# The last two weight pieces in plain float32 and a later start of the layer norm's chain, in a two-branch encoder layer on eight cores

## What was changed

Two edits. `channel_tiles` 0 is put at the second piece of the third `ma` chunk (step 243) in place of the sixth of the second (231), and with it, by the plan's arithmetic, the whole chain: `channel_sum` 0 to 246, `centre` 247, `ln_square` 249, `channel_tiles` 1 to 252, `channel_sum` 1 to 255, `ln_root` 256, `ln_scale` 258, `ln_silu` 260, `conv_branch` 265, `conv_high` 266 (behind `merge_gate` ma 3), `conv_low` 267. No other stage has another step.

The last two pieces, 336 and 337 (`out` 3, 6 and 7), are no longer split. TensorE multiplies `w_raw` as it landed, in plain float32, with a float32 copy `mg_f` of the last four tiles of `merged`, which ScalarE makes from the same PSUM bank as `mg_hi`, once `mg_lo` of these tiles has been made. A piece then is two matmuls in place of six. `USED` counts the pieces that TensorE uses, `SPLIT` those that are split.

```diff
@@ make_plan
-    n = where["chunk", "ma", 1, 5]
+    n = where["chunk", "ma", 2, 1]
     at("dve", n, "channel_tiles", 0)
@@ after the plan
-SPLIT = {}
+UNSPLIT = (len(STREAM) - 2, len(STREAM) - 1)
+USED, SPLIT = {}, {}
 for _n, _u in enumerate(STREAM):
     if _u[0] not in RAW_ONLY:
-        SPLIT[_n] = len(SPLIT)
+        USED[_n] = len(USED)
+        if _n not in UNSPLIT:
+            SPLIT[_n] = len(SPLIT)
@@ multiplied
-    return SPLIT[n] + 1
+    return USED[n] + 1
@@ build
+        mg_f = sb("mg_f", [P, HC, OWN])
@@ ScalarE, merged_high
                     act.activation(mg_hi[:, HC * j:HC * (j + 1)].rearrange("p j q -> p (j q)"), ps[:, B_SC + j % 2, 0:HC * OWN], ACT.Copy).then_inc(mg_hi_ready, 1)
+                    if j == KT // HC - 1:
+                        act.wait_ge(mg_lo_ready, j + 1)
+                        act.activation(mg_f[:].rearrange("p j q -> p (j q)"), ps[:, B_SC + j % 2, 0:HC * OWN], ACT.Copy).then_inc(mg_f_ready, 1)
@@ TensorE, piece
-                pe.wait_ge(lo_ready, SPLIT[n] + 1)
+                if n in SPLIT:
+                    pe.wait_ge(lo_ready, SPLIT[n] + 1)
+                else:
+                    pe.wait_ge(*slot_landed(n))
+                    pe.wait_ge(mg_f_ready, 1)
@@ TensorE, out
-                        for m, (x, w) in enumerate(frames_first(n, (mg_hi, mg_lo))):
-                            mm = pe.matmul(ps[0:OWN, B_F + j % 2], x[:, k], w[:, CW * kk:CW * (kk + 1)],
-                                           start=(k == 0 and m == 0), stop=(k == KT - 1 and m == 2))
+                        if n in SPLIT:
+                            for m, (x, w) in enumerate(frames_first(n, (mg_hi, mg_lo))):
+                                mm = pe.matmul(ps[0:OWN, B_F + j % 2], x[:, k], w[:, CW * kk:CW * (kk + 1)],
+                                               start=(k == 0 and m == 0), stop=(k == KT - 1 and m == 2))
+                        else:
+                            mm = pe.matmul(ps[0:OWN, B_F + j % 2], mg_f[:, k - KT + HC], w_raw[:, n % RING, CW * kk:CW * (kk + 1)],
+                                           start=False, stop=(k == KT - 1))
...
-                if n in SPLIT:
+                if n in USED:
                     piece(n)
```

More of the change, by code:

```diff
@@ L531, in build @@
         yb_hi_ready, yb_lo_ready = sem("yb_hi_ready"), sem("yb_lo_ready")
+        mg_f_ready = sem("mg_f_ready")
         m_evac, mg_ready, mg_turned, mg_hi_ready, mg_lo_ready, y_mult, y_ready = (
```

## The program it belongs to

```python
mod = jnp.einsum('bd,de->be', jax.nn.silu(c), w_ada) + b_ada
shift, scale, gate = jnp.split(mod, 3, axis=-1)
h = _rmsnorm(x, norm_g) * (1 + scale[:, None]) + shift[:, None]
z = jnp.einsum('btd,de->bte', h, w_in)
q, k, v, f_logit, g_a, glu_in, g_b, m_a, m_b = jnp.split(z, _split_points(), axis=-1)
...   # forgetting attention -> attn, for the prompt or for the sample
y_a = attn * jax.nn.silu(g_a)
ga_lin, ga_gate = jnp.split(glu_in, 2, axis=-1)
u = ga_lin * jax.nn.sigmoid(ga_gate)
cv, new_buf = _depthwise_causal(u, buf0, conv_w, conv_b)
cv = jax.nn.silu(_layernorm(cv, ln_g, ln_b))
y_b = cv * jax.nn.silu(g_b)
p_a = jnp.einsum('btc,cd->btd', y_a, w_oa)
p_b = jnp.einsum('btc,cd->btd', y_b, w_ob)
merged = jax.nn.sigmoid(m_a) * p_a + jax.nn.sigmoid(m_b) * p_b
out = jnp.einsum('btd,de->bte', merged, w_out)
x = x + gate[:, None] * out
```

## Where the time went without the edit

| | |
|---|---|
| median of 3 runs | 638.08 us (637.81 to 664.14) |
| the profiled execution | 639.1 us; span of its slowest core (core 1) 637.4 us |
| spans of the 8 cores | 630.1 to 637.4 us |
| TensorE matmul | busy 593.2 us, 93% of the span |
| VectorE | 473.8 us, 74% |
| ScalarE | 369.2 us, 58% |
| GpSimd | 184.5 us, 29% |
| DMA | 192.53 MB, mean 302 GB/s, 95.1% of 16 engines' span |

### One profiled run, no edit

One profiled execution on the slowest core, in us unless ns is written; L12 is line 12 of the kernel. 1 busy time (PEld: TensorE's weight loads), 2 busy tenths in 40 slices (PEclk: granted clock), 3 DMA queues, 4 the chain that ended last, 5 costly groups with the idle time before them and its releaser, 6 DMA issues.

```text
span 637.4 us, 8524 instructions; the slowest of 8 cores (630.1 to 637.4 us)
## 1 busy us (share of the span) xinstructions
PE 593.2 (93%) x3146; PEld 398.9 (63%) x3146; DVE 473.8 (74%) x498; ACT 369.2 (58%) x467; POOL 184.5 (29%) x147
## 2 busy tenths in 40 slices
PE   6469899999999999999999999999989999899986
PEld 4137666668576777776777777765555565556553
DVE  3523333347688777789999987977977887999786
ACT  5423333337666746474755637667658976676663
POOL 2000000000000000099999909999920002000000
PEclk9769999999999999999999999999989999799999
DMA  8999999999999999999999999979979999999991
GB/s 240 315 339 318 323 321 333 321 323 333 324 291 303 274 325 290 330 279 324 274 309 302 313 301 302 296 244 273 323 231 314 339 339 310 326 345 314 342 317 63
DMA packets 56937, 192.53 MB, mean 302 GB/s; under 512 B 9966, under 2 KB 10350, under 8 KB 56383
## 3 DMA queue, kind: packets, MB, share of 16 engines
q1 hardware_dynamic: 56896, 191.99, 95.1%
HBM read 190.62 MB, written 1.34 MB: 301 GB/s over the span
## 4 chain that ended last, share of the span: by engine, by line
PE 52%; DMA 24%; POOL 13%; DVE 5%; ACT 3%; SPq 2%; issue 1%; POOLq 0%; ACTq 0%; DVEq 0%
DMA w_raw<-in_w 20%; PE ps L1481 19%; PE ps L1462 11%; POOL acc L695 7%; POOL taps L689 6%; PE ps L1498 5%; PE ps L1292 5%; DVE w_lo L929 2%; DMA x_t<-in_x 2%; PE ps L1511 2%; PE ps L1399 2%; PE ps L1418 2%; PE ps L1263 2%; ACT w_hi L719 2%; DMA past_k<-in_past_k 1%
## 5 line engine op out<-in xcount | busy, mean ns | idle before, releaser
L929 DVE TENSOR_TENSOR w_lo<-w_raw,w_hi 128x1024 fp32r<-128x1024 f32 (+1 forms) x242 | 320.7, 1354 | 72.5 <-ACT w_hi L719 71.8
L719 ACT ACTIVATE w_hi<-w_raw 128x1024 fp32r<-128x1024 f32 (+1 forms) x242 | 248.1, 1048 | 131.2 <-DMA w_raw<-in_w 86.9
L689 POOL TENSOR_TENSOR taps<-ext,conv_w 128x296 f32<-128x296 f32 x62 | 80.4, 1298 | 285.0 <-DVE ext L1100 280.5
L1481 PE MATMUL ps<-w_hi,h_hi 128*74 128x512 f32 (+1 forms) x288 | 116.3, 404 | 2.6 <-DVE w_lo L929 2.5
L1481 PE MATMUL ps<-w_lo,h_hi 128*74 128x512 f32 (+1 forms) x288 | 113.6, 394 | 0.0
L1481 PE MATMUL ps<-w_hi,h_lo 128*74 128x512 f32 (+1 forms) x288 | 113.3, 393 | 0.0
L695 POOL TENSOR_TENSOR acc<-taps,acc 128x296 f32<-128x296 f32 x58 | 93.7, 1616 | 0.0
L1481 PEld LDWEIGHTS ps<-w_hi,h_hi 128*74 128x74 f32 (+1 forms) x288 | 43.1, 150 | 29.1 <-DVE w_lo L929 8.5
L1481 PEld LDWEIGHTS ps<-w_lo,h_hi 128*74 128x74 f32 (+1 forms) x288 | 43.0, 149 | 23.8 <-issue 0.5
L1462 PE MATMUL ps<-h_hi,w_hi 128*128 128x512 f32 x144 | 56.6, 393 | 0.0
L1462 PE MATMUL ps<-h_hi,w_lo 128*128 128x512 f32 x144 | 56.2, 390 | 0.0
(11 more groups left out here) (193 smaller groups left out, 749.0 us busy)
## 6 DMA issues: line engine op xcount, KB each, us to landing
w_raw<-in_w SPq DMA_DIRECT2D x322, 512.0 KB, 9.1
w_raw<-in_w_kv SPq DMA_DIRECT2D x16, 448.0 KB, 10.9
past_v<-in_past_v SPq DMA_DIRECT2D x8, 576.0 KB, 6.6
x_t<-in_x SPq DMA_DIRECT2D x4, 1024.0 KB, 11.0
past_k<-in_past_k SPq DMA_DIRECT2D x8, 512.0 KB, 8.3
x_own<-in_x_own SPq DMA_DIRECT2D x4, 128.0 KB
out_y<-y_out SPq DMA_DIRECT2D x4, 128.0 KB
ext<-in_state SPq DMA_DIRECT2D x1, 416.0 KB, 11.4
```

What stands on the lines that cost most here:

```text
L689: pool.tensor_tensor(taps[:, w % 2], ext[:, four, w:w + OWN], conv_w[:, four, w:w + 1].broadcast_to([P, HC, OWN]), ALU.mult).then_inc(conv ...
L719: act.activation(w_hi[:, s % PARTS, 0:w], w_raw[:, n % RING, 0:w], ACT.Copy).then_inc(hi_ready, 1)
L929: dve.tensor_tensor(w_lo[:, n % RING, 0:w], w_raw[:, n % RING, 0:w], w_hi[:, s % PARTS, 0:w].bitcast(F32), ALU.subtract).then_inc(lo_ready, 1)
L1481: mm = pe.matmul(ps[0:WIN - first, chunk_bank(name, c)], x[:, k, first:WIN], w[:, CW * kk:CW * (kk + 1)], start=(k == 0 and m == 0), stop= ...
```

## On the chip

New time over old: 0.9948, so faster.

The changed kernel takes 635.02 us (median of 11 runs); the kernel before, run beside it, 638.57 us. The ratio is 0.9948, with a 95% interval of 0.9934 to 0.9963: 3.3 us less (2.4 to 4.2), within 2% of before. The ratio leaves out the executions in the slower state (651.78 us here, 664.14 before), so it is not quite the quotient of the two medians. The forecast was 634.3 us, in a range of 632.0 to 637.2.

A forecast was written before the change was run, and what follows sets the result against it. It took the DMA loads to bound the kernel. The removed wait (-4.5 us) and the plain pieces (+0.7) made -3.8, from 638.08 to 634.3 us, other costs lying under TensorE's cover; the range was 632.0 to 637.2 us.

The forecast's parts named there:

- The bound: Whole kernel: loads set the end; what is not fetched at 468 to 476 us is paid at the end.
- The cover for TensorE: From 597 to 628 us TensorE idles 4.1 us, taken as cover for what the change costs it earlier.
- 1. The wait goes: At `channel_tiles` 0, VectorE's 3.21 us wait for GpSimd's convolution and the loads' rest go: -4.5 us, bounds 3.4 and 5.1.
- 2. VectorE beside GpSimd: At the old wait, three splits at 1.71 us beside GpSimd lose 0.8 us, free by TensorE's 1.5 us lag.
- 3. The new place: Chain from step 243, about 479 us: no convolution wait, four table loads, 2 to 4 us of TensorE, covered at the end.
- the second rival: Table loads and silus at steps 256 to 260 make TensorE stand 3 us, clock falls: 636.9 us, chance 0.15.
- 4. `mg_f`: At piece 315, ScalarE's copy delays `w_hi` and TensorE by 2.0 us, made good in four pieces, under the same cover.
- 5. The plain pieces: Last two pieces: float32 matmuls take 1.72 us against 1.44 each, last record longer: +0.7 us, bounds 0 and +1.8.
- What would show it: Signs for right (no GpSimd wait, full DMA share, later landings) and wrong (new TensorE stand at pieces 260 to 266).
- Nothing comes of it: Rival: after 505 us cores share the loads' rate, the gain is given back, float32 cost stays: 638.8 us, chance 0.13.
- The unsplit pieces pay: Rival: at the tail TensorE waits for the last `w_lo`, so skipping splits gains 1.5 us: 632.1 us, chance 0.10.
- The wait moves to ScalarE: Rival: stand and low clock at the silus plus `mg_f` total 6.7 us, 2.6 over cover: 636.9 us, chance 0.15.

The follow-up runs named there:

- the short bias: The changed kernel with GpSimd's add of the gate's bias cut to 8 of 2048 columns: ratio to the kernel before 0.9962 (0.9941 to 0.9983).
- 1 MB less: The changed kernel loading and splitting only half of each of pieces 290 to 293: ratio to the kernel before 0.9906 (0.9872 to 0.994).
- the move alone: The kernel before with only the layer norm's chain moved to step 243, all pieces split: ratio 0.9935 (0.9909 to 0.9961), 4.2 us less.
- the two sizes of added matmuls: The changed kernel with 3 or 9 more matmuls (2.6 or 7.7 us) ahead of `gate_sum`: ratios to the kernel before 0.9951 and 1.0006.
- the kernel with three table loads: The changed kernel with `channel_tiles` 0 at step 245, so `merge_gate` 2 precedes the root: ratio to the kernel before 0.9946 (0.9926 to 0.9965).
- the kernel with the shortened convolution: The kernel before with four of GpSimd's last convolution operations on 2 of 74 columns: ratio 0.9957 (0.9936 to 0.9978), 2.8 us less.

## Afterwards

### Why the prediction was right, and where it was not

*The bound.* That loads set the end holds for the time of the slowest core, as far as these runs tell: less TensorE time (the short bias), and 2.6 us more, change nothing; 1 MB less does. It does not hold core by core: the slowest core of the move alone ends in 24.00 us of TensorE without a gap. The cover for TensorE was read as 4.1 us from one window of before and is 4.2 in the changed kernel by the two sizes of added matmuls. That they agree is partly luck: the changed kernel's own window over the same 31 us shows 2.6 us of idle time, less than the added work found.

*1. The wait goes.* No row of L1177 waiting for GpSimd is left, share and clock are as forecast. Predicted -4.5 us, bounds 3.4 and 5.1; the move alone gives -4.2 (-2.5 to -5.9).

*2. VectorE beside GpSimd.* 1.65 us a split and nothing lost on TensorE (16.00 of 16.00 busy). By the Trainium skill ("SBUF — State Buffer", section "SBUF: two separate sides") one of the two engines is shut out for the length of the other's instruction. The rows show both slowed at once, 1.65 for 1.16 and 1.55 to 1.81 for 0.69 to 0.82. Taking turns at whole instructions would make a split and one operation last 1.16 + 0.8 = 2.0 together; the split took 1.65, so less is lost than by the rule. The convolution ends at 468.9 us on core 1, the core of the earlier trace rows; forecast was 469.

*3. The new place: this step failed in part.* "No wait" of the chain for the convolution is right, and so are the four table loads (499.36, 503.19, 506.99 and 516.81 us on core 6). The price on TensorE, put at 2 to 4 us, is a little over that on core 6: from the last matmul ahead of the stand to the ninth behind it 516.80 - 510.52 = 6.28 us pass (rows in the last section), where nine take 9 x 0.23 = 2.1, so 4.2 are lost. On the other cores TensorE stands 1.7 to 3.5 us in all. What failed is what I held against the second rival, "splits stand between them, and 5.8 us of pieces in hand". Only two splits stand between the two table loads shown. At the second, TensorE had 510.52 + 0.39 - 506.99 = 3.9 us in hand and not 5.8. And I had counted the hold of the silus alone: behind it come one `w_hi` and one `w_lo`, so that TensorE goes on only at 513.38, 6.4 us later; even 5.8 us in hand would have left a stand of 0.6. The stand was 2.5 us at once and the clock followed. So the rival had the mechanism, but nothing of it was seen at the end: the loads' queue stayed full (share 0.99 to 1.01), and the kernel with three table loads, which does more there, is no faster.

*4. `mg_f`.* The timeline of ScalarE at step 311 of the changed kernel:

```profile
590.73 0.40 ACT L911 ACTIVATE mg_hi<-ps 128x296 fp32r<-128x296 f32 x1
592.49 0.42 ACT L914 ACTIVATE mg_f<-ps 128x296 f32<-128x296 f32 x1 [1.36 <-DVE mg_lo L1212]
592.81 3.16 ACT L724 ACTIVATE w_hi<-w_raw 128x1024 fp32r<-128x1024 f32 x3
596.33 1.06 ACT L724 ACTIVATE w_hi<-w_raw 128x1024 fp32r<-128x1024 f32 x1 [0.36 <-DMA w_raw<-in_w]
```

The `w_hi` behind it starts 592.81 - 591.1 = 1.7 us late (2.0 predicted). Three run end to end, and at the next ScalarE waits for its load again: made good in three pieces, four predicted.

*5. The plain pieces.* 2.97 + 3.45 = 6.42 us for four pieces, where it was 5.77: +0.65, predicted +0.7. Measured in the time +1.2 (-0.1 to +2.4) on the kernel before, and 1.8 between two medians later. Right in sign, as far as the intervals let one say; whether more than the 0.7 is real stays open, as an end-to-end difference of 1 us is inside them. The wait of `w_hi` for its load until 627.47 shows that this load came late, not which of its 16 engines was last.

*What would show it.* Two signs missed, and one of those for "wrong", the new stand with a low clock behind it, came true. The first of the two: the loads issued in 463 to 480 us were to land after more than 7 us. They take 6.5, between the 5.2 of before and the backlog that follows; the rows are issue to landing, of 463 to 480 and then of 480 to 500 us:

```profile
DMA to landing us min/median/max: 4.9/6.5/7.9
...
DMA to landing us min/median/max: 7.9/9.7/10.9
```

The backlog of 480 to 500 us is that of before, 9.6. The second: the last landing is not 4.5 us sooner in the profiled execution. The last load is issued at 613.0 and lands 12.1 us later, at 625.1, where the last `w_hi` waited for its load until 627.47: 2.4 sooner, about as the spans are apart, 637.4 - 635.2 = 2.2. Core 6 was here the one that was late, on the others the span is 2 to 7 us shorter; one execution against another is too coarse for a term of 4.5 us, and the kernel with one edit beside before is what showed it.

*The rivals.* "Nothing comes of it" falls: the move alone gains 4.2 us, and 1 MB less gains 2.7. "The unsplit pieces pay" falls: in neither pair do they gain, and in both the median is higher with them. "The wait moves to ScalarE" came true up to its end: the stand and the clock were there, the time was not. Its sum set 6.7 us of loss against 4.1 of cover. On core 6 the loss was 4.2 and the 1.7 of `mg_f`, 5.9 and so over 4.1 too, and behind it 4.2 us of cover were still left. The likely reason, which no run tests by itself: a stand at 510 us also has the idle time of TensorE at 540 to 550 us to go into (10 - 6.12 = 3.9 us before, 2.2 in the changed kernel), which the window from 597 us does not count. That the forecast time held in spite of a loss larger than the cover it relied on is in this respect luck.

So the sum is -4.2 + 1.2 by the two halves, -3.0, and -3.3 measured, where it was -4.5 + 0.7 = -3.8. Each half is known to no better than 1 to 2 us.

### What to carry to other kernels

Ask of a wait whether the loads rest while it lasts. A stand of TensorE of 2 to 3 us cost some 4 us where the loads' queue ran empty (share 0.24), and nothing that a run could show where it stayed full (share 1.0). Measure the cover of an engine that is not the bound by adding work to it in two sizes: here 2.6 us vanished and 7.7 came out as 3.5. When you count what an engine has in hand against a hold, count the hold to the moment when the next piece is ready for it, with every stage on the way. And saving a split on other engines is no gain if the price is on the engine that ends last.

### What the runs showed of the hardware

A stand of TensorE of 2.5 us was followed by the lower clock here. The timeline of TensorE on core 6 of the changed kernel:

```profile
510.52 0.39 PE L1493 MATMUL ps<-w_lo,h_hi 128*74 128x512 f32 x1
513.38 0.70 PE L1493 MATMUL ps<-w_hi,h_hi 128*74 128x512 f32 x1 [2.47 <-DVE w_lo L937]
513.88 0.63 PE L1493 MATMUL ps<-w_hi,h_lo 128*74 128x512 f32 x1
514.30 0.63 PE L1493 MATMUL ps<-w_lo,h_hi 128*74 128x512 f32 x1
...
516.80 0.40 PE L1493 MATMUL ps<-w_lo,h_hi 128*74 128x512 f32 x1
```

The starts are 0.43 us apart behind it and 0.23 before it; the granted clock is 1.00 again in the window from 520 us. The Trainium skill ("TensorE: Matmul & The Clock Gate", section "Part 1: The HAM clock gate (the "warmup" mystery)") has the clock at one of two levels by how busy TensorE has been, and the trace agrees as to the two levels. The length of a stand alone does not say which comes. A stand of 0.9 us, in the kernel with the shortened convolution, left the clock at 1.00, but so did the stands of 2.9 and 2.8 us at the old wait on cores 4 and 5 of the kernel before (core 4 in the earlier trace rows), where core 1 fell to 0.61 behind 2.9 us; and core 1 of the changed kernel fell to 0.61 behind a stand of only 1.8 us, while core 4 kept 1.00 behind as long a one. So a low clock behind a stand must be read core by core, and a forecast can only give it a chance.

The other surprise is GpSimd's add to a single partition. Its timeline row in the changed kernel, and VectorE's beside it:

```profile
537.55 4.97 POOL L706 TENSOR_TENSOR gate_acc<-gate_acc,b_row 1x2048 f32<-1x2048 f32 x1 [64.07 <-DMA b_row<-in_b_gate]
...
536.86 9.02 DVE L937 TENSOR_TENSOR w_lo<-w_raw,w_hi 128x1024 fp32r<-128x1024 f32 x4 [0.55 <-ACT w_hi L724]
```

Four splits take 9.02 us where 4 x 1.16 = 4.6 would do: 4.4 us lost to a GpSimd instruction of 4.97 on one partition of 128. Here VectorE was all but shut out for its length, as it was not by the short ones at 470 us. Nothing in the time came of it, as the kernel with the short bias shows; where TensorE has no cover, it is worth trying such an add on another engine.
